# Output-weight quarters between the attention steps, Silu of the gates ahead of them, and the query tiles in the order 1, 4, 2, 3

**Profile.** One profiled execution on the slowest core, in us unless ns is written; L12 is line 12 of the kernel. 1 busy time (PEld: TensorE's weight loads), 2 busy tenths in 40 slices (PEclk: granted clock), 3 DMA queues, 4 the chain that ended last, 5 costly groups with the idle time before them and its releaser, 6 DMA issues.

```text
span 1546.9 us, 20891 instructions
## 1 busy us (share of the span) xinstructions
PE 1503.6 (97%) x8203; PEld 1247.2 (81%) x8203; DVE 1063.1 (69%) x1564; ACT 688.2 (44%) x1193; POOL 291.4 (19%) x224
## 2 busy tenths in 40 slices
PE   4999999999999999989999999999999999989988
PEld 3888888888888897977878988888888888767667
DVE  6798688889889763259885784556634724688464
ACT  3433551322314544357774632322323534777571
POOL 0200013223232000058880011111100011100220
PEclk9999999999999999999999999999999999999999
DMA  9775257578484314230001164443422231221101
GB/s 332 244 267 180 82 201 251 183 250 298 181 289 169 109 33 163 82 115 2 2 1 46 65 225 163 143 135 113 161 98 92 86 109 55 80 81 59 55 1 55
DMA packets 108807, 203.34 MB, mean 131 GB/s; under 512 B 6041, under 2 KB 13478, under 8 KB 108710
## 3 DMA queue, kind: packets, MB, share of 16 engines
q1 hardware_dynamic: 108710, 202.01, 38.2%
HBM read 199.90 MB, written 2.10 MB: 131 GB/s over the span
## 4 chain that ended last, share of the span: by engine, by line
PE 80%; DVE 10%; issue 3%; ACT 3%; DMA 2%; POOL 1%; SPq 1%; DVEq 0%; POOLq 0%; ACTq 0%
PE PS L2234 46%; PE PS L2187 20%; DVE MACC L1330 3%; PE PS L2569 3%; DVE WL L1296 2%; PE PS L2596 2%; PE PS L2559 2%; PE PS L2258 1%; DMA MRAW<-in_ada_w_dram 1%; POOL MROW L506 1%; PE PS L2728 1%; DMA X<-in_x_dram 1%; PE PS L2750 1%; DMA RAW<-in_ff_w_out_dram 1%; PE PS L2561 1%
## 5 line engine op out<-in xcount | busy, mean ns | idle before, releaser
L747 ACT ACTIVATE WH<-RAW 128x2048 fp32r<-128x2048 f32 (+1 forms) x111 | 208.1, 1886 | 364.1 <-DMA RAW<-in_ff_w_in_dram 223.3
L1296 DVE TENSOR_TENSOR WL<-RAW,WH 128x2048 fp32r<-128x2048 f32 (+1 forms) x105 | 265.1, 2545 | 120.8 <-ACT WH L747 120.6
L506 POOL PARTITION_ALL_REDUCE MROW<-MACC x26 | 123.3, 4743 | 601.6 <-DVE MACC L1330 514.4
L2234 PE MATMUL PS<-WH,HIDh 128*128 128x512 f32 (+1 forms) x576 | 217.4, 378 | 0.0
L2234 PE MATMUL PS<-WH,HIDl 128*128 128x512 f32 (+1 forms) x576 | 217.3, 377 | 0.0
L2234 PE MATMUL PS<-WL,HIDh 128*128 128x512 f32 (+1 forms) x576 | 217.3, 377 | 0.0
L2234 PE MATMUL PS<-HTh,WH 128*128 128x512 f32 (+1 forms) x520 | 202.5, 389 | 0.6 <-DVE WL L1296 0.6
L2234 PE MATMUL PS<-HTl,WH 128*128 128x512 f32 (+1 forms) x520 | 202.4, 389 | 0.0
L2234 PE MATMUL PS<-HTh,WL 128*128 128x512 f32 (+1 forms) x520 | 202.3, 389 | 0.0
L1330 DVE SCALAR_TENSOR_TENSOR MACC<-MRAW,CS,MACC 128x512 f32<-128x512 f32 x168 | 126.3, 752 | 8.4 <-DMA MRAW<-in_ada_w_dram 0.9
L2234 PEld LDWEIGHTS PS<-WH,HIDh 128*128 128x128 f32 x576 | 108.4, 188 | 20.5 <-issue 0.2
(11 more groups left out here) (349 smaller groups left out, 2999.1 us busy)
## 6 DMA issues: line engine op xcount, KB each, us to landing
MRAW<-in_ada_w_dram SPq DMA_DIRECT2D x44, 1024.0 KB, 7.4
RAW<-in_ff_w_in_dram SPq DMA_DIRECT2D x32, 1024.0 KB, 5.4
RAW<-in_ff_w_out_dram SPq DMA_DIRECT2D x32, 1024.0 KB, 5.0
RAW<-in_w_in_dram SPq DMA_DIRECT2D x16, 1024.0 KB, 5.3
MRAW<-in_w_ada_dram SPq DMA_DIRECT2D x12, 1024.0 KB, 8.3
RAW<-in_a_w_in_dram SPq DMA_DIRECT2D x8, 1024.0 KB, 9.7
MRAW<-in_kv_ada_w_dram SPq DMA_DIRECT2D x8, 1024.0 KB, 6.2
RAW<-in_kv_w_dram SPq DMA_DIRECT2D x6, 1024.0 KB, 5.3
```

The costliest lines, as they stand in the source:

```text
L506: pool.partition_all_reduce(MROW[:], MACC[:], P, RADD).then_inc(m_red, 1)
L747: act.activation(WH[:, wslot(u), 0:width(u)], RAW[:, u % 4, 0:width(u)], ACT.Copy).then_inc(w_hi, 1)
L1296: dve.tensor_tensor(WL[:, u % 4, 0:width(u)], RAW[:, u % 4, 0:width(u)], WH[:, wslot(u), 0:width(u)].bitcast(F32), ALU.subtract).then_inc( ...
L2234: mm = pe.matmul(po, a, b_, start=(k == 0 and i == 0), stop=(k == KT - 1 and i == len(ops) - 1), skip_group_check=len(ops) > 3)
```

**Old kernel.**

| what | value |
|---|---|
| median time of 3 runs (range) | 1549.31 us (1549.24 to 1551.76) |
| the profiled execution: its time, its span | 1548.64 us, 1546.9 us |
| busy share of the span: TensorE, VectorE, ScalarE, GpSimd | 97%, 69%, 44%, 19% |
| stretch of 1480 to 1490 us: TensorE, VectorE, ScalarE busy | 9.60, 6.21, 8.20 of 10.00 us |
| stretch of 1493 to 1497 us: TensorE, VectorE, ScalarE busy | 1.44, 4.00, 3.71 of 4.00 us |
| granted clock, 1463 to 1466 us and 1466 to 1469 us | 0.80 and 0.63 |
| the chain of waits enters the exponentials of the longest tile | at 1474.06 and, a head later, at 1483.01 us |
| longest single wait of a turning product for ScalarE's copy | 2.6 us |

**Task.**

```python
def block(args):                                  # one tile of 128 queries
    dist = (tpos[:, None] - spos[None, :]).astype(jnp.float32)
    mask = dist >= 0.0
    bias = -slopes[:, None, None] * dist
    s1 = jnp.einsum('bhqd,bhkd->bhqk', qb1, k1f) * inv + bias
    s2 = jnp.einsum('bhqd,bhkd->bhqk', qb2, k2f) * inv + bias
    p1 = jax.nn.softmax(jnp.where(mask, s1, -jnp.inf), axis=-1)
    p2 = jax.nn.softmax(jnp.where(mask, s2, -jnp.inf), axis=-1)
    return jnp.einsum('bhqk,bhkd->bhqd', p1 - lam * p2, vf)
...
df_o = _rmsnorm(df_o, subln_g) * (1.0 - lam_init)
df_out = _from_blocks(df_o) * jax.nn.silu(df_g)
mixed = jnp.concatenate([sb_out, df_out], axis=-1)
out = mixed @ w_out
return x + gate[:, None, :] * out
```

**Change tried.** The two high halves of the output weight become eight quarters of 128x512 each, one at the end of each of ScalarE's passes 1 to 8, behind the exponentials. The two low halves go from GpSimd to VectorE, as eight quarters at the end of its passes 1 to 8, behind the row maxima; each waits for its own high quarter. The Silu of the four gates moves from pass 12 to between the exponentials of step 0 and step 1, ahead of the loop. Within each head the query tiles come in the order of index 0, 3, 1, 2. The first root of the sums moves from pass 14 to pass 13, its epsilon into pass 13 on VectorE.

```diff
@@ -304,10 +304,14 @@
     DF_BANKS, DF_TURN, DF_PV = ((0, 1), (2, 3), (5, 6)), 4, 7
     DF_SUMS = (slice(0, 12), slice(12, 16))
 
+    def df_tile(n_):
+
+        return (0, 3, 1, 2)[n_ % TT]
+
     def df_scores_in(n_):
 
         a, b = DF_BANKS[n_ % 3]
-        return PS[:, a:b + 1, 0:P * (n_ % TT + 1)]
+        return PS[:, a:b + 1, 0:P * (df_tile(n_) + 1)]
 
     QK_BANK = 6
 
@@ -639,12 +643,6 @@
             pool.tensor_copy(ZK[o, 1, :], SQT[s, j, :]).then_inc(z_sk, 1)
             pool.wait_ge(z_sk, 2 * h + 2)
 
-        def lo(u):
-
-            pool.wait_ge(w_hi, u + 1)
-            pool.tensor_tensor(WL[:, u % 4, :], RAW[:, u % 4, :], WH[:, wslot(u), :].bitcast(F32), ALU.subtract
-                               ).then_inc(w_lo_out, 1)
-
         pool.wait_ge(z_r, 3 * SB_HEADS)
         for h in range(2, DF_HEADS):
             slope(h)
@@ -654,12 +652,10 @@
             pool.wait_ge(d_rc, n_ + 1)
             if n_ >= 2:
                 pool.wait_ge(d_nr, n_ - 1)
-            pool.tensor_scalar(SM[:, 6 + n_ % 2:7 + n_ % 2], SM[:, 8 + n_:9 + n_], SM[:, 41:42],
+            at_ = 8 + n_ - n_ % TT + df_tile(n_)
+            pool.tensor_scalar(SM[:, 6 + n_ % 2:7 + n_ % 2], SM[:, at_:at_ + 1], SM[:, 41:42],
                                SM[:, 44 + n_ % 4:45 + n_ % 4], ALU.mult, ALU.mult).then_inc(d_co, 1)
             pool.wait_ge(d_co, n_ + 1)
-            if n_ == 3:
-                lo(2 * OUT_CHUNK)
-        lo(2 * OUT_CHUNK + 1)
 
 
 
@@ -1160,30 +1156,41 @@
                            ).then_inc(dn_n, 1)
 
         def df_exps(n_):
-            L = P * (n_ % TT + 1)
+            L = P * (df_tile(n_) + 1)
             act.wait_ge(d_nm, n_ + 1)
             if n_ >= 3:
                 act.wait_ge(d_t, n_ - 2)
             for e in range(2):
                 c_ = 2 * (n_ % 3) + e
-                total = (8 + n_, 44 + n_ % 4)[e]
+                total = (8 + n_ - n_ % TT + df_tile(n_), 44 + n_ % 4)[e]
                 act.activation(DB[c_][:, 0:L], PS[:, DF_BANKS[n_ % 3][e], 0:L], ACT.Exp, bias=SM[:, c_:c_ + 1],
                                accum_out=SM[:, total:total + 1]).then_inc(d_ex, 1)
 
         def df_copy(n_):
-            L = P * (n_ % TT + 1)
+            L = P * (df_tile(n_) + 1)
             act.wait_ge(d_t, n_ + 1)
             if n_ >= 2:
                 act.wait_ge(d_pv, n_ - 1)
             act.activation(DT[:, n_ % 2, 0:L], PS[:, DF_TURN, 0:L], ACT.Copy).then_inc(d_pt, 1)
 
         def df_out(n_):
-            h, i = n_ // TT, n_ % TT
+            h, i = n_ // TT, df_tile(n_)
             act.wait_ge(d_pv, n_ + 1)
             act.activation(DO[:, h, P * i:P * i + P], PS[:, DF_PV, 0:P], ACT.Copy).then_inc(d_o, 1)
-            if i == TT - 1:
+            if n_ % TT == TT - 1:
                 act.wait_ge(d_o, n_ + 1)
                 act.activation(DS[h][:], DO[:, h, :], ACT.Square).then_inc(d_sq, 1)
+
+        def out_hi_quarter(i):
+
+            u, c_ = 2 * OUT_CHUNK + i // 4, slice(512 * (i % 4), 512 * (i % 4) + 512)
+            if i == 0:
+                act.wait_ge(w_used, OUT_CHUNK)
+            elif i == 4:
+                act.wait_ge(full, 4 * CHUNK_GROUP[OUT_CHUNK - 1] + 4)
+            if i % 4 == 0:
+                act.wait_ge(w_in[u % 4], 16 * (u // 4 + 1))
+            act.activation(WH[:, u % 4, c_], RAW[:, u % 4, c_], ACT.Copy).then_inc(w_hi_out, 1)
 
         def df_root(part):
             c_ = DF_SUMS[part]
@@ -1218,8 +1225,12 @@
                 for part in range(2):
                     sb_log(h + 1, part)
             else:
-                for n_ in range(3):
-                    df_exps(n_)
+                df_exps(0)
+                act.wait_ge(ev_a, freed(n.group)[0] + 12)
+                for j in range(DF_HEADS):
+                    act.activation(DG[:, j, :], DG[:, j, :], ACT.Silu).then_inc(d_si, 1)
+                df_exps(1)
+                df_exps(2)
             df_unit(2 * h)
             if h < SB_HEADS - 1:
                 for part in range(2):
@@ -1233,12 +1244,12 @@
             if h == SB_HEADS - 1:
                 df_copy(0)
                 df_exps(3)
-            if h % 2:
+            if h % 2 and h < SB_HEADS - 1:
                 hi_two(2 * DF_CHUNK + h + 1)
             df_unit(2 * h + 1)
             for i in qk_turns(h)[1:]:
                 qk_turned(i)
-            if h % 2:
+            if h % 2 and h < SB_HEADS - 1:
                 hi_two(2 * DF_CHUNK + h + 2)
         n.group, n.chunk = 67, OUT_CHUNK
         for n_ in range(1, DF_STEPS + 1):
@@ -1247,10 +1258,9 @@
             df_out(n_ - 1)
             if n_ + 3 < DF_STEPS:
                 df_exps(n_ + 3)
-            if n_ == 12:
-                for h in range(DF_HEADS):
-                    act.activation(DG[:, h, :], DG[:, h, :], ACT.Silu).then_inc(d_si, 1)
-            elif n_ == 14:
+            if n_ <= 8:
+                out_hi_quarter(n_ - 1)
+            elif n_ == 13:
                 df_root(0)
         df_root(1)
         for h in range(DF_HEADS):
@@ -1292,7 +1302,7 @@
 
         def lo(u, at_=None):
 
-            dve.wait_ge(w_hi, at_ or u + 1)
+            dve.wait_ge(w_hi, at_ or (u - 1 if u > 2 * OUT_CHUNK else u + 1))
             dve.tensor_tensor(WL[:, u % 4, 0:width(u)], RAW[:, u % 4, 0:width(u)],
                               WH[:, wslot(u), 0:width(u)].bitcast(F32), ALU.subtract).then_inc(w_lo, 1)
 
@@ -2006,6 +2016,13 @@
             r = SM[:, 44 + n_ % 4:45 + n_ % 4]
             dve.wait_ge(d_ex, 2 * n_ + 2)
             dve.reciprocal(r, r).then_inc(d_rc, 1)
+
+        def out_lo_quarter(i):
+
+            u, c_ = 2 * OUT_CHUNK + i // 4, slice(512 * (i % 4), 512 * (i % 4) + 512)
+            dve.wait_ge(w_hi_out, i + 1)
+            dve.tensor_tensor(WL[:, u % 4, c_], RAW[:, u % 4, c_], WH[:, u % 4, c_].bitcast(F32), ALU.subtract
+                              ).then_inc(w_lo_out, 1)
 
         def head_sums(h):
 
@@ -2119,9 +2136,12 @@
                 recip(n_ + 2)
             if n_ + 3 < DF_STEPS:
                 negmax(n_ + 3)
+            if n_ <= 8:
+                out_lo_quarter(n_ - 1)
             if n_ in (5, 9, 13):
                 head_sums(n_ // TT - 1)
-        with_eps(0)
+                if n_ == 13:
+                    with_eps(0)
         norm_recips(0)
         for h in range(3):
             head_scaled(h)
@@ -2736,13 +2756,13 @@
             pe.wait_ge(d_nr, n_ + 1)
             if n_ >= 1:
                 pe.wait_ge(d_pt, n_)
-            for kt in range(n_ % TT + 1):
+            for kt in range(df_tile(n_) + 1):
                 mm = pe.transpose(PS[:, DF_TURN, P * kt:P * kt + P], DB[2 * (n_ % 3)][:, P * kt:P * kt + P], IDENT[:])
             mm.then_inc(d_t, 1)
 
         def df_values(n_):
 
-            h, i = n_ // TT, n_ % TT
+            h, i = n_ // TT, df_tile(n_)
             pe.wait_ge(d_pt, n_ + 1)
             if n_ >= 1:
                 pe.wait_ge(d_o, n_)
@@ -2820,7 +2840,7 @@
                 pe.wait_ge(ev_a, freed(67)[0])
             df_values(n_ - 1)
             if n_ == 13:
-                pe.wait_ge(w_lo_out, 1)
+                pe.wait_ge(w_lo_out, 4)
                 pe.wait_ge(z_ol, SB_HEADS)
                 pe.wait_ge(d_ex, 30)
                 out_first(1)
@@ -2832,7 +2852,7 @@
         out_first(0)
         pe.wait_ge(d_o, DF_STEPS)
         out_first(3).then_inc(w_used, 1)
-        pe.wait_ge(w_lo_out, 2)
+        pe.wait_ge(w_lo_out, 8)
         n.tile += 8
         for k in range(4, KT):
             pe.wait_ge(tile_rdy, n.tile - 8 + k + 1)
```

More of the change, by code:

```diff
@@ L271, in program @@
         "sq", "ss", "eps", "sd", "rs", "on", "turned", "gated", "gates"))
-    w_lo_out, d_co = sem("w_lo_out"), sem("d_coef")
+    w_hi_out, w_lo_out, d_co = sem("w_hi_out"), sem("w_lo_out"), sem("d_coef")
     pool_passed, sync_passed = sem("pool_passed"), sem("sync_passed")
```

**Forecast.** A loop between VectorE and ScalarE, more than TensorE, was taken to bound the steps. 12 - 3.6 - 2.6 + 0.7 = +6.5 us gave 1555.8 us, expected 1548 to 1560; chance of slower by over 0.2% 0.72.

**Outcome.** New time over old: 1.0041, so close to no change.

The changed kernel takes 1556.39 us (median of 5 runs, 1555.79 to 1557.82) against 1550.49 us of the kernel before beside it (5 runs, 1549.24 to 1551.76): a ratio of 1.0041, with a 95% interval of 1.0027 to 1.0054. It is about 6 us slower.

A forecast was written before the change was run, and what follows sets the result against it.

The forecast's parts named there:

- main step: Passes 1 to 8: quarters lengthen the VectorE-ScalarE loop, everything one after another, 1.5 us a step, 12 us in eight.
- the 8.95 us of a head in the kernel before: Kernel before: four steps take 8.95 us by the chain of waits, 2.24 us each, set by VectorE and ScalarE.
- The loop between VectorE and ScalarE, not TensorE, sets the pace of a step: Within the steps: exponentials wait for maxima, next maxima for a reciprocal behind those exponentials; 2.24 us a step.
- 1.5 us more for each of eight steps, 12 us: Passes 1 to 8: quarters of 0.47 and 0.64 us plus the unhidden difference, less overlap, lengthen each step.
- 3.6 us given back by the two whole high halves: Last value copy and first steps: two high parts of 1.89 us no longer hold them up, saving 3.6 us.
- 2.6 us from the Silu's old place: Pass 12: the Silu and its table load, 3.4 us, made TensorE wait 2.6 us; that goes.
- 0.7 us lost by the Silu and a further table load ahead of the loop: Ahead of the loop: a further load returning to the exponentials delays the last values product by about 0.7 us.
- The order of the tiles leaves a head's sum as it is: Within a head: the new tile order levels the passes, but the loop's sum over a head stays.
- TensorE's clock as a risk upwards: TensorE's granted clock could make the kernel slower than the forecast 1555.8 us; no size given.

**Why the prediction was right.**

The forecast was 1555.8 us, slower by 6.5; the measurement was 1556.39 us, slower by 5.9. Its main step held, and the main cause of the loss is shown: **each low quarter of the output weight stood behind VectorE's row maxima and waited for ScalarE's high quarter, which stood behind the exponentials of those same maxima, so in eight passes quarter, difference, reciprocal, maxima and exponentials ran one after another, and a head of four steps took 15.24 us instead of 8.95.** With the same eight low quarters moved two passes later, in front of the reciprocal that waits for exponentials anyway, a head took 9.52 us and the kernel 1543.38 us, where the kernel before took 1549.2: the same work, 11.1 us less from the output weight's transfer to the first store.

One reading of the prediction does not hold. It took the 8.95 us of a head in the kernel before for the length of a loop between VectorE and ScalarE. The chain of waits that it read them from goes through TensorE's products for 6.2 of these 8.95 us (1475.34 to 1481.57) and through ScalarE for nearly all of the rest (L2740 turns a step, L2750 multiplies it by the values; the products of the scores are left out here):

```profile
1475.34 0.52 PE PS L2740 x3
1475.86 0.48 PE PS L2750 x4
...
1480.66 0.91 PE PS L2750 x8
1481.57 0.02 issue
1481.59 0.29 ACT DO L1183
```

Step by step:

- **The loop between VectorE and ScalarE, not TensorE, sets the pace of a step.** Right with the change: from the first quarter on, no wait of the maxima ended on TensorE. Wrong for the kernel before, as the lines above show. With the halves back, in the new order of the tiles, the chain of waits goes between VectorE and ScalarE alone and a head takes 8.47 us.
- **1.5 us more for each of eight steps, 12 us.** Right: the eight steps whose exponentials the quarters hold back took 29.91 us, 12.0 us more than two heads of 8.95. In part that is luck, since 8.95 was not the length of this loop; against two heads of 8.47 it is 13.0 us.
- **3.6 us given back by the two whole high halves, which ScalarE no longer makes ahead of the steps.** Right in size, as far as two traces show. The exponentials of step 4 began 40.97 us after the output weight's transfer with the change and 42.77 before, 1.8 us earlier; and the first four of the eight steps before took 10.69 us instead of 8.95, 1.7 us that the change does not have. Together that is 3.5 us. With the halves put back and the quarters gone, the exponentials of step 4 came 1.5 us later than with the change (42.49 us). That all of the 3.5 us is the high halves' is not shown: GpSimd's first low half ran in the same steps.
- **2.6 us from the Silu's old place.** Right: with the Silu alone put back in pass 12 the stretch from the weight's transfer to the first store is 2.60 us longer and the kernel takes 1558.78 us.
- **0.7 us lost by the Silu and a further table load ahead of the loop.** Wrong: nothing was lost. With the Silu put back, ScalarE had an idle 4.45 us there, waiting for the maxima of step 1, and the loop began equally early with and without it (the second exponential of step 4 at 41.32 and 41.34 us after the weight's transfer). The trace before already had 3.26 us of idle time there, which the prediction did not set against the 4.8 us of the Silu and its loads.
- **The order of the tiles leaves a head's sum as it is.** Right for the change: 15.24 us in either order. It does not hold in general: with the halves back a head took 8.47 us in the new order, where the chain no longer goes through TensorE, against 8.95 us before in the old one. No other edit lies in the passes compared, but the order was not tried alone in that loop.
- **TensorE's clock as a risk upwards.** The granted clock did fall, to a mean of 0.76 to 0.83 in stretches of 10 us, and to 0.50 at 1493 to 1496 us, half of full speed, that is 1.2 of 2.4 GHz, after TensorE had idled 1.83 us. It cost little as far as the traces show, but no run tried it by itself. In the steps with quarters the loop did not wait for TensorE; behind them, from 1492.06 us, the chain does go through it, and four score products of 512 columns took 2.01 us, where they took 1.06 before. But from the exponentials of step 12 to the first store it took 35.10 us, against 34.70 with the low quarters moved away, where the granted clock was 1.00 in every stretch read from 1445 to 1515 us.

The sum as measured in the stretch of 100.19 us before and 105.98 after: 12.0 for the eight steps, less 1.8 ahead of them, less 1.7 within the first four, less 2.7 behind them (37.78 us before from the exponentials of step 12 to the first store, 35.10 after) is the +5.8 us that the two traces show. The forecast of +6.5 was above it by the 0.7 us that were not lost.

**What to carry to other kernels.**

Idle time of an engine is usable only if the work put there waits for nothing later than what ends the idle time: a filler that needs a result of the other engine from the same pass turns two overlapping halves of a loop into one serial chain; here quarters of 0.6 and 0.7 us did. Before placing filler, write down the loop that sets the pace as a list of waits, put the filler in front of the wait that leaves the idle time, and feed it from a pass or two earlier: here both moves of the low quarters together were the difference between 1556.4 and 1543.4 us. The share of busy time does not say whether TensorE sets the pace; follow the chain of waits. In a head of the kernel before TensorE was shown busy for 8.54 of 8.95 us and the chain went through it; with the halves back in the new order it was shown busy for all of 8.47 us and the chain went beside it.

**What the hardware showed that was not expected.**

A small instruction of VectorE can be held for the whole of one of GpSimd's. With the halves back on GpSimd, a difference of 128x384 took 4.59 us, where the same form takes 0.61; it began 0.4 us after GpSimd's subtraction of 4.54 us, and ended 0.4 us after it. VectorE's timeline and then GpSimd's (of that kernel with the quarters undone):

```profile
1465.23 4.59 DVE L2018 SCALAR_TENSOR_TENSOR DB<-DB,SM,DB 128x384 f32<-128x384 f32 x1
```

```profile
1464.86 4.54 POOL L649 TENSOR_TENSOR WL<-RAW,WH 128x2048 fp32r<-128x2048 f32 x1 [1.25 <-ACT WH L752]
```

In the kernel before, a VectorE instruction on 128x12 took 4.52 us beside GpSimd's second half, where it takes 0.16 us in the changed kernel: most of VectorE's 4.00 busy us between 1493 and 1497 us there is this hold. But a difference that had begun 0.1 us ahead of GpSimd's first half took its ordinary 0.74 us, and there GpSimd's subtraction took 5.03 us instead of 4.54; and the maxima, which read from PSUM, ran at their ordinary length beside it. The Trainium skill, in "SBUF — State Buffer", section "Who interferes with whom", says that a VectorE instruction with two SBUF inputs contends with a GpSimd instruction that reads SBUF, and that the order of issue decides which of them blocks. The trace agrees, with 4.59 us for 0.61 where GpSimd was first.

A switch of ScalarE's function set cost 1.28 us ahead of the loop and no more: the load at 1452.54 us ends at 1453.82, and the next exponential starts at 1453.84. The Trainium skill, in "ScalarE: Activation LUTs", section "What ACT_TABLE_LOAD costs", gives about 1283 ns for the load and about 1380 ns more for a drain, 2.66 us a switch. The load agrees; the drain does not show in this trace.
